# Weight pieces loaded through two DMA queues instead of one

### What does this kernel compute?

```python
def reference(x, mem, ...):
    h = rmsnorm(x, ln_mix)
    hq, hf, hi, hg, mq, mk, mv, ga, gb = split(h @ w_in)
    ya = hgrn2(hq, hf, hi, hg, lb, hg_norm)      # gated linear recurrence
    yb = moba(mq, mk, mv, rel_bias)              # attention with a bias by distance
    x = x + (sigmoid(ga) * (ya @ w_up_a) + sigmoid(gb) * (yb @ w_up_b)) @ w_out
    x = x + cross_attn(rmsnorm(x, ln_cross), rmsnorm(mem, ln_mem), wq, wk, wv, wo)
    x = x + peer(rmsnorm(x, ln_ffn), peer_query, peer_subkeys, peer_u, peer_v)
    return rmsnorm(x, ln_final)

def peer(h, ...):     # 16384 experts, 8 heads, the 16 best experts for each head and token
    s_top, i_top = top_k(scores of both halves of the query, 16)
    s_fin, e_idx = top_k(sums of pairs, 16)
    act = gelu(einsum('td,thkd->thk', h, expert_u[e_idx]))
    return einsum('thk,thkd->td', softmax(s_fin) * act, expert_v[e_idx])
```

### What was edited?

The loop that loads a piece becomes a function of the engine that issues it. SP issues the even pieces, GpSimd the odd ones: 1 to 13 ahead of its memset of the octet tile, 15, 17 and 19 behind the bias work and ahead of the wait for `f_ready`, and 21 to 55 behind the keys and ahead of the gathers. Slots, semaphores, waits for a slot and the order in which pieces are used stay as they are.

```diff
--- before.py
+++ after.py
@@ -237,25 +237,25 @@
 
             eng.wait_ge(turned, TURNS.index(name) + 1)
 
+        def load(eng, n):
+
+            if n >= SLOTS:
+                eng.wait_ge(w_used, n - SLOTS + 1)
+            if n in (FIRST_PIECE["sub0"], FIRST_PIECE["sub1"]):
+                eng.dma_start(ring[:, n % SLOTS, 0:D], subkeys[0 if n == FIRST_PIECE["sub0"] else 1]).then_inc(w_here[n % SLOTS], 16)
+            else:
+                eng.dma_start(ring[:, n % SLOTS], weights[n]).then_inc(w_here[n % SLOTS], 16)
+
         @block.sync
         def _(sp):
             sp.dma_start(pack[:, :], packed).then_inc(S("pack_here"), 16)
             sp.dma_start(x_sb[:, 0:4], xT[0]).then_inc(S("x_here0"), 16)
             sp.dma_start(x_sb[:, 4:KD], xT[1]).then_inc(S("x_here1"), 16)
-            subs = [FIRST_PIECE[f"sub{i}"] for i in range(STAGES)]
-
-            def load(n):
-                if n >= SLOTS:
-                    sp.wait_ge(w_used, n - SLOTS + 1)
-                if n in subs:
-                    sp.dma_start(ring[:, n % SLOTS, 0:D], subkeys[subs.index(n)]).then_inc(w_here[n % SLOTS], 16)
-                else:
-                    sp.dma_start(ring[:, n % SLOTS], weights[n]).then_inc(w_here[n % SLOTS], 16)
-            for n in range(12):
-                load(n)
+            for n in range(0, 12, 2):
+                load(sp, n)
             sp.dma_start(mem_sb[:, :, :], mem).then_inc(S("mem_here"), 16)
-            for n in range(12, PIECES):
-                load(n)
+            for n in range(12, PIECES, 2):
+                load(sp, n)
             sp.wait_ge(S("y_ready"), 1)
             sp.dma_start(out, l["y"]).then_inc(S("out_done"), 16)
             sp.wait_ge(S("out_done"), 16)
@@ -276,6 +276,8 @@
             for at in (0, OWN):
                 nc.gpsimd.memset(e["restart"][:, :, at:at + 1], 0.0).then_inc(S("pool_ready"), 1)
 
+            for n in range(1, SLOTS, 2):
+                load(pool, n)
             step(nc.gpsimd.memset(flat(octet_lhsT[0:BUCKETS + 1]), 0.0))
             pool.wait_ge(S("bias_in_here"), 32)
             heads = relb[0:BUCKETS + 1, :].rearrange("p (j g) -> p g j", g=MB_G)
@@ -301,9 +303,14 @@
                     step(last)
                 else:
                     last.then_inc(S("bias_ready"), 1)
+            for n in range(SLOTS + 1, 20, 2):
+                load(pool, n)
             pool.wait_ge(S("f_ready"), 1)
             nc.gpsimd.tensor_scalar(flat(e["k"]), flat(e["f"]), -1.0, 1.0, ALU.mult, ALU.add).then_inc(S("k_ready"), 1)
 
+
+            for n in range(21, PIECES, 2):
+                load(pool, n)
 
             def gather(dst, table, index, here):
                 pool.indirect_dma_start(dst, None, table, bass.IndirectOffsetOnAxis(ap=index.bitcast(u32), axis=0)).then_inc(here, 16)
```

### What does the profiler show before the change?

One profiled execution on the slowest core, in us unless ns is written; L12 is line 12 of the kernel. 1 busy time (PEld: TensorE's weight loads), 2 busy tenths in 40 slices (PEclk: granted clock), 3 DMA queues, 4 the chain that ended last, 5 costly groups with the idle time before them and its releaser, 6 DMA issues.

```text
span 292.0 us, 3980 instructions; the slowest of 8 cores (289.5 to 292.0 us)
## 1 busy us (share of the span) xinstructions
PE 189.9 (65%) x1646; PEld 105.8 (36%) x1646; DVE 114.6 (39%) x275; ACT 42.3 (14%) x112; POOL 55.0 (19%) x71
## 2 busy tenths in 40 slices
PE   1999999999999875567687469303057523422434
PEld 0878888754754532104573127101011000000001
DVE  2710178852240311001110006607899545445362
ACT  3100111410261201010101002000211000000003
POOL 5049601000000000000000002752047532300000
PEclk9999999999999999665979656755555555555555
DMA  7999999999999999999999999999999999999960
GB/s 190 312 333 337 336 332 340 336 338 340 344 329 341 333 336 342 343 342 331 346 334 350 325 337 310 340 324 341 347 352 319 331 349 330 342 338 343 323 222 22
DMA packets 13846, 93.89 MB, mean 321 GB/s; under 512 B 1599, under 2 KB 1920, under 8 KB 2948
## 3 DMA queue, kind: packets, MB, share of 16 engines
q1 hardware_dynamic: 8784, 60.00, 61.1%
q0 software_dynamic: 4896, 33.56, 33.8%
q10 hardware_dynamic: 148, 0.08, 0.2%
HBM read 93.50 MB, written 0.13 MB: 321 GB/s over the span
## 4 chain that ended last, share of the span: by engine, by line
DMA 45%; PE 37%; DVE 5%; another core or an unknown queue 5%; issue 3%; POOL 2%; ACT 2%; SPq 1%; ACTq 0%; DVEq 0%; POOLq 0%
PE bank L342 34%; DMA ring<-in_weights 23%; DMA ring<-in_experts,arena 20%; PE bank L602 1%; DMA relb<-in_rel_bias 1%; POOL ring L309 1%; DVE arena L985 1%; POOL memT L284 1%; DVE arena L914 1%; PE bank L381 1%; PE bank L504 1%; SPq L253 1%; DVE arena L911 1%; ACT arena L740 0%
## 5 line engine op out<-in xcount | busy, mean ns | idle before, releaser
L342 PE MATMUL bank<-ring,arena 128*32 128x256 f32 (+3 forms) x704 | 64.9, 398 | 8.0 <-DMA ring<-in_weights 3.7
L602 PE MATMUL bank<-ring,arena 128*32 128x256 f32 x256 | 34.5, 634 | 53.2 <-DVE arena L979 53.0
L309 POOL DMA_INDIRECT ring<-in_experts,arena x34 | 34.1, 1002 | 170.4 <-DVE arena L932 130.3
L985 DVE SCALAR_TENSOR_TENSOR arena<-ring,arena 128x1024 f32<-128x1024 f32 x32 | 39.2, 1226 | 29.4 <-DMA ring<-in_experts,arena 29.3
L342 PEld LDWEIGHTS bank<-ring,arena 128*32 128x32 f32 (+1 forms) x704 | 31.0, 120 | 37.2 <-issue 18.2
L602 PEld LDWEIGHTS bank<-ring,arena 128*32 128x32 f32 x256 | 6.5, 140 | 81.1 <-DVE arena L979 80.0
L342 PE MATMUL bank<-arena,ring 128*128 128x256 f32 x128 | 30.8, 405 | 0.0
L342 PEld LDWEIGHTS bank<-arena,ring 128*128 128x128 f32 x128 | 26.0, 205 | 4.5 <-issue 0.6
L342 PE MATMUL bank<-ring,xg 128*32 128x256 f32 x192 | 16.6, 480 | 13.8 <-DMA ring<-in_weights 13.7
L750 ACT ACTIVATE arena<-arena 128x1 f32<-128x1 f32 x32 | 6.5, 203 | 67.2 <-DVE arena L985 63.1
L342 PEld LDWEIGHTS bank<-ring,xg 128*32 128x32 f32 x192 | 6.0, 126 | 22.5 <-DMA ring<-in_weights 17.9
(11 more groups left out here) (183 smaller groups left out, 173.0 us busy)
## 6 DMA issues: line engine op xcount, KB each, us to landing
ring<-in_weights SPq DMA_DIRECT2D x54, 1024.0 KB, 32.2
x_sb<-in_xT SPq DMA_DIRECT2D x2, 512.0 KB, 5.2
mem_sb<-in_mem SPq DMA_DIRECT2D x1, 1024.0 KB, 35.7
ring<-in_subkeys SPq DMA_DIRECT2D x2, 512.0 KB, 33.5
ring<-in_experts,arena POOLq DMA_INDIRECT x34, 28.7
out<-arena SPq DMA_DIRECT2D x1, 128.0 KB, 1.7
pack<-in_packed SPq DMA_DIRECT2D x1, 96.5 KB, 2.8
onehot_sb<-in_onehot ACTq DMA_DIRECT2D x1, 41.2 KB
```

The costliest lines, as they stand in the source:

```text
L309: pool.indirect_dma_start(dst, None, table, bass.IndirectOffsetOnAxis(ap=index.bitcast(u32), axis=0)).then_inc(here, 16)
L342: return nc.tensor.matmul(o, lhsT, rhs, start=start, stop=stop)
L602: last = nc.tensor.matmul(y[j * OWN:(j + 1) * OWN, 0:T].rearrange("p (b c) -> p b c", c=P), l["cd"][:, n % 4, :], v[:, j], start=False, st ...
L985: STT(out=l["junk"], in0=ring[:, slot(n), 0:D], scalar=1.0, in1=l["H"], op0=ALU.mult, op1=ALU.mult, accum_out=l["dots"][:, n:n + 1]).then_ ...
```

### How long did it take before?

| | |
|---|---|
| timed runs | 292.24, 292.28, 292.79 us |
| profiled execution, its own time | 293.88 us |
| span of its slowest core | 292.0 us (cores 289.5 to 292.0) |
| busy: PE, DVE, ACT, POOL | 189.9, 114.6, 42.3, 55.0 us |
| DMA of this core | 93.89 MB, mean 321 GB/s |
| queue q1 (issued by SP) | 60.00 MB, 61.1% of 16 engines' span |
| queue q0 (issued by POOL) | 33.56 MB, 33.8% |

### Faster or slower?

The kernel now needs 0.52% more time.

The changed kernel takes 294.77 us (median of 10 runs, 294.00 to 294.96) against 292.73 us for the kernel before on the same chip (10 runs, 292.24 to 294.07). The ratio, which compares fast runs, is 1.0052, with a 95% interval of 1.0037 to 1.0067: slower by 0.5%, about 1.5 us; the two medians lie 2.0 us apart. The forecast of 292.6 us was near no change; its range, 290.6 to 296.0 us, holds the measured time.

A forecast was written before the change was run, and what follows sets the result against it. The prediction took DMA to bound the kernel: 292.28 us + 0 us removed + 0 to 1 us of thinner queue = about 292.6 us, 8 times in 10 between 290.6 and 296.0 us.

The forecast's parts named there:

- DMA bounds the kernel and no byte is removed: Whole kernel: 93.89 MB moved at DMA shares mostly near 1.00; the change removes no byte, so 0 us removed.
- Seven issues on GpSimd: Start, ahead of the octet tile: 1.0 us each, about 7 us added; tile complete near 14 us instead of 7.6 us.
- The keys of the recurrence: Behind the bias work: the keys, at 47.25 us before, wait until six pieces are used, near 57 us.
- The thinner queue near 50 us: At 51 us: 5 MB queued, or 15 us; a 7 us shift leaves some 8 us; cost 0 to 1 us.
- the turn from weights to gathers: End of weights: odd pieces stand ahead of the gathers in one queue; last weights may land sooner, bytes remain; no cost.
- The way to a faster kernel: At 176 to 182 us: two queues close the gap, mean rate rises 0.5%, giving 290.9 us; faster by over 0.2%: 0.25.
- The slower side: Near 50 us: issues costing twice as much run the queue dry for 3 to 6 us, giving 295 to 298 us.

### Why was the prediction half right?

The cause: by about 181 us few weights are left to load, and then only gathers of expert rows can fill the DMA engines. The first gather needs an index computed from weight pieces 46 to 50. In the changed kernel the sync engine's queue, with the even pieces, also carries the 1 MB load of `mem`, so the even pieces land behind the odd ones: on core 0 piece 49 at 167.1 us, piece 48 at 173.5 us. The first gather moves from a median of 176.3 us to 180.8 us over the cores, and the DMA engines run dry: on core 0 the share is 0.81 from 180 to 182 us and 0.34 from 182 to 184 us, and from 182 to 188 us it is 0.69, against 0.97 before. The changed kernel took 294.77 us, and 293.07 us (beside 293.37 us for the kernel before) with only the load of `mem` moved to GpSimd's queue. Three more kernels bear it out; ratios are to the kernel before on the same chip:

| kernel | first gather, median of cores, us | ratio (95% interval) | mean span of a core, us |
|---|---|---|---|
| two queues up to piece 41, then one | 175.6 | 1.0003 (0.9988 to 1.0018) | 290.6 |
| before | 176.3 | 1 | 290.0 |
| changed, `mem` on GpSimd's queue | 177.6 | 0.9995 (0.9980 to 1.0010) | 290.6 |
| before, first gather held back on GpSimd | 180.5 | 1.0060 (1.0039 to 1.0081) | 291.1 |
| changed | 180.8 | 1.0052 (1.0037 to 1.0067) | 291.4 |
| one queue up to piece 41, then two | 184.0 | 1.0138 (1.0115 to 1.0161) | 293.9 |

The gather times are those of one profiled execution of each kernel; the changed kernel's last column comes from its own ten runs, taken apart from the others. With the first gather at 177.6 us or earlier the slowest core takes as long as before, within 0.2%. At 180.5 us the time is 0.6% longer with nothing else changed.

The last column shows a second, smaller cost. Both kernels that use two queues up to piece 41 and have their first gather in time still take 0.6 us longer on the average core (standard errors below 0.1 us). All three kernels with two queues up to piece 41 moved 336.8 or 336.9 GB/s per core from 60 to 170 us, the three with one queue up to there 338.3 or 338.4, at a DMA share of 1.00. Of the 1.4 us that the average core loses in the changed kernel, this is the smaller part, and in the time of the slowest core it does not show. Its reason stays open: the kernel with two queues only from piece 42 on already used both from 111 us on and still moved 340.5 GB/s from 110 to 170 us (340.8 before), so a second queue alone does not explain it.

Point by point:

- DMA bounds the kernel and no byte is removed: right. 93.89 MB both times, at a DMA share of 1.00 from 60 to 170 us.
- Seven issues on GpSimd were to cost 1.0 us each, by the row of the gathers: too high. They took 3.85 us, 0.54 us each for a plain load. The octet tile was complete at 10.2 us in place of 7.6, a shift of 2.6 us and not 7, also because GpSimd had stood idle for 2.41 us ahead of the copies into it, waiting for the bias table, and part of the issues fell into that wait. The keys of the recurrence were forecast near 57 us and came at 54.59 us.
- The thinner queue near 50 us was to be covered at a cost of 0 to 1 us: right for the slowest core. The share was 0.99 from 20 to 50 us, and with two queues up to piece 41 and one after it the kernel took 293.25 us, as long as before (293.37 us), all of that start included. The average core did lose 0.6 us, which lies within the forecast's 0 to 1 us.
- At the turn from weights to gathers "the last weights may land sooner, yet the bytes remain", a cost of nothing: this step failed. It counted bytes and did not ask which piece lands last and what waits for it. The forecast treated two queues as one order, but they are two orders, and the one without `mem` ran ahead. The term was 0; the kernel came out 0.5% slower, about 1.5 us, and with `mem` moved, which removes the lag, it was as fast as before (293.07 us).
- The way to a faster kernel was that a second queue closes the gap at 176 to 182 us and raises the mean rate by 0.5%: it did not. The gap (a share of 0.90, so 0.6 us) stood on core 0 alone; the other seven cores had 0.96 to 1.00. On core 0 idle DMA time from 176 to 188 us grew from 0.8 to 2.3 us. With `mem` moved the gap did close on core 0 (1.00), and the kernel was still no faster than before (0.9995), as the rate had not risen.
- The slower side was placed near 50 us, by issues of twice the cost. The loss came at 182 us, by another way. The forecast's sum allowed a loss of 0 to 1 us, from another cause. That its range, 290.6 to 296.0 us, holds the measured time is luck: the upper part of the range was there for a dry queue near 50 us, which did not come.

The two queues shared the engines evenly while both had work: in the trace of the changed kernel, core 0, GpSimd's queue moved 166 and the sync engine's 168 GB/s from 20 to 50 us. So 1 MB more in one queue, the load of `mem`, sets its pieces back by about 6 us (1.05 MB at 168 GB/s, an estimate). Up to `mem` the pieces landed side by side (piece 8 at 40.4 us, 9 at 40.6 us), although the sync queue had also loaded the 1 MB of `x` ahead of them; behind `mem` the order was turned (14 at 66.3 us, 15 at 60.6 us), and it was still turned at the end (48 at 173.5 us, 49 at 167.1 us). The other cores show the same, with 5.4 to 7.2 us between 49 and 48. The Trainium skill, DMA: Bandwidth & Descriptors, section Queues, rings and completion order, says that each DMA engine takes its queue rows with work in turn, a packet at a time; by that rule the queue with fewer bytes ahead of a piece lands it sooner, and the trace agrees (25.8 us for odd pieces, 33.9 us for even ones).

### What carries over to other kernels?

Before a stream is split over queues that share the same engines, add up the bytes ahead of each piece in its own queue, small one-off loads included: here one load of 1 MB in one of two queues put neighbouring pieces about 6 us out of order. Then look for the one point where new transfers depend on data of the stream, and compare the time of that piece with the time at which all queued bytes are gone. Where the stream must be split, balance the queues (with the load of `mem` moved to the other queue the kernel took 293.07 us, the kernel before 293.37 us) or keep the last pieces before such a point in one queue (with the last 14 pieces in the sync engine's queue: 293.25 us). And read every core: a cost of 0.6 us on the average core was hidden behind the slowest one.

### What was not expected of the hardware?

After a gap the gathers run slower for a while at a full DMA share. On core 0 the changed kernel moved 294 and 303 GB/s from 188 to 194 and from 194 to 200 us (324 and 335 before). As a mean of the eight cores from 188 to 200 us it was 311 GB/s; the kernel before moved 337, the changed kernel with `mem` in the other queue 330, and the kernel before with its first gather held back by 4.7 us of memsets on GpSimd 308. From 250 to 280 us core 0 of the changed kernel is back at 339. What slows them was not tried and stays open.

The sync engine issues faster when it has half of the pieces. Its load instructions, before and after (min/median/max ns, first and last start):

```profile
L253 SPq DMA_DIRECT2D ring<-in_weights x54: 327/1476/8017, 2.1 to 153.8; - x54
```

```profile
L247 SPq DMA_DIRECT2D ring<-in_weights x27: 327/328/1041, 2.1 to 158.5; - x27
```

A median of 1476 ns fell to 328 ns, and the longest from 8.0 to 1.0 us. The engine has nothing else to do, and no gain in time is seen from it: with `mem` moved, where it issues as few pieces, the kernel took as long as before (0.9995).
